# Reciprocals of the softmax sums by DMA and GpSimd instead of Ln and Exp on ScalarE

## What was changed

`LOOK` goes from 3 to 4, the exponentials' buffers from four to six, the `osb` buffers from two to three. ScalarE's part of `div` falls away. SyncE sends one row of each head's sums (partitions 0 and 64) to `sums`, 64 partitions of 16 elements; GpSimd adds the sink where there is one and raises to the power -1; SyncE writes that to `scrR` in DRAM and reads it back onto 128 partitions of `osb`; GpSimd multiplies as before. GpSimd's two parts are set `REC` and `DIV` steps after the unit's last PV. SyncE now follows the plan, so that stores and table loads stand between these transfers. The merge's wait for the products goes by token tile.

```diff
-LOOK = 3
+LOOK = 4
+NP = 6
+REC = (3, 3)
+DIV = (7, 9)
...
     for br in range(2):
         if br == 1:
             for t in range(NT):
+                later(2)
                 fillers([("ks", 0, t), ("qs", 0, t)] if t < 3 else [("ks", 0, t)])
...
-            if ended:
-                plan.append(("div", ended.pop(0)))
+            later(1)
...
                 if s.final:
-                    ended.append(s)
-        plan.append(("div", ended.pop(0)))
+                    ended.append((clock[0] + REC[br], "rec", s))
+                    ended.append((clock[0] + DIV[br], "div", s))
+    later(99)
...
         def p_tile(s):
-            return sqb[:, 2 * (s.no % 4):2 * (s.no % 4) + 2, 0:s.n]
+            n = 2 * (s.no % NP)
+            return sqb[:, n:n + 2, 0:s.n] if n < 8 else sqc[:, n - 8:n - 6, 0:s.n]
...
-                    if dc == 0 and t == 0:
-                        e.wait_ge(y_done, len(units))
+                    if dc == 0:
+                        e.wait_ge(y_done, len(units) - 4 + t)
...
-                elif what == "div":
-                    s = p[1]
-                    n = s.unit
...
-                    e.activation(rstd[:, n % 2, :], osb[:, n % 2, 1, :], AF.Ln, bias=add, scale=1.0).then_inc(o_ln, 1)
-                    e.wait_ge(o_ln, n + 1)
-                    e.activation(rstd[:, n % 2, :], rstd[:, n % 2, :], AF.Exp, scale=-1.0).then_inc(o_rec, 1)
...
+                elif what == "rec":
+                    s = p[1]
+                    n = s.unit
+                    part = sums[:, n % 2, :]
+                    e.wait_ge(d_sum, 16 * (n + 1))
+                    if s.br == 1:
+                        if n == 20:
+                            e.wait_ge(a_es, 1)
+                        e.tensor_tensor(part, part, es[0:64, s.c:s.c + 1].to_broadcast([64, 16]), ALU.add).then_inc(o_add, 1)
+                    if n == 0:
+                        e.wait_ge(v_set, 3)
+                    if s.br == 1:
+                        e.wait_ge(o_add, n - 19)
+                    e.tensor_tensor(part, part, minus[:], ALU.pow).then_inc(o_rec, 1)
                 elif what == "div":
                     s = p[1]
                     n = s.unit
-                    e.wait_ge(o_rec, n + 1)
+                    e.wait_ge(d_all[n % 2], 16 * (n // 2 + 1))
                     e.wait_ge(o_ev, n + 1)
-                    dst, o, r = yT[:, 4 * s.br + s.c, tsl(s.t)], osb[:, n % 2, 0, :], rstd[:, n % 2, :]
+                    dst, o, r = yT[:, 4 * s.br + s.c, tsl(s.t)], osb_of(n)[:, 0, :], osb_of(n)[:, 1, :]
...
+            def spread(n):
+
+                e.wait_ge(d_rec, 16 * (n + 1))
+                e.dma_start(out=osb_of(n)[:, 1, :], in_=scrR[n % 4].unsqueeze(1).to_broadcast([2, 64, 512])
+                            ).then_inc(d_all[n % 2], 16)
+
+            def reciprocals(n):
+
+                part = sums[:, n % 2, :]
+                e.wait_ge(o_ev, n + 1)
+                e.dma_start(out=part, in_=osb_of(n)[0:65:64, 1, :]).then_inc(d_sum, 16)
+                if waiting:
+                    spread(waiting.pop())
+                e.wait_ge(o_rec, n + 1)
+                e.dma_start(out=scrR[n % 4].rearrange("a (q n) -> (a q) n", n=16), in_=part).then_inc(d_rec, 16)
+                waiting.append(n)
...
+            for p in plan:
+                if p[0] == "PV" and p[1].final:
+                    reciprocals(p[1].unit)
+                    if p[1].br == 0 and p[1].c == 3 and p[1].t == 0:
+                        load_cs(0)
+                        load_cs(1)
+                elif p[0] == "div" and waiting == [p[1].unit]:
+                    spread(waiting.pop())
+                elif p[0] == "pj":
+                    key = p[1:]
+                    if key in stores and stores[key] > 4:
+                        store(key)
+                    if key == ("ks", 0, 4):
+                        change_over(4)
+                    if key in rope_no:
+                        n = rope_no[key]
+                        if key[0] == "ks":
+                            e.wait_ge(r_done, n + 1)
+                            change_over(key[2])
+                        load = cs_load(n) + 2
+                        if (n == len(ropes) - 1 or cs_load(n + 1) != cs_load(n)) and load < 16:
+                            e.wait_ge(r_done, n + 1)
+                            load_cs(load)
```

More of the change, by code:

```diff
@@ L140, in build @@
     scrX = nc.dram_tensor("scrX", [NT, 128, 4096], F32).ap()
+    scrR = nc.dram_tensor("scrR", [4, 2, 512], F32).ap()
     B = Banks()
@@ L315, in fillers, with later @@
             plan.append(("pj",) + key)
+    clock = [0]
+    def later(n):
+        clock[0] += n
+        for at in sorted((a for a in ended if a[0] <= clock[0]), key=lambda a: a[0]):
+            plan.append(at[1:])
+            ended.remove(at)
     for br in range(2):
@@ L404, in build @@
         s_full, l_full, p_full, p_free, k_full = sem("s_full"), sem("l_full"), sem("p_full"), sem("p_free"), sem("k_full")
-        o_full, o_ev, o_ln, o_rec, y_done = [sem(n) for n in ("o_full", "o_ev", "o_ln", "o_rec", "y_done")]
+        o_full, o_ev, o_add, o_rec, y_done = [sem(n) for n in ("o_full", "o_ev", "o_add", "o_rec", "y_done")]
+        d_sum, d_rec = sem("d_sum"), sem("d_rec")
+        d_all = [sem(f"d_all{i}") for i in range(2)]
         r_dve, r_mul, r_done = sem("r_dve"), sem("r_mul"), sem("r_done")
@@ L432, in build @@
         es = put("es", [128, 4], F32)
+        sums = put("sums", [64, 2, 16], F32)
+        minus = put("minus", [64, 16], F32)
         sqb = put("sqb", [128, NCH, 512], BF16)
@@ L459, in build @@
         kn = [put(f"kn{i}", [128, T], BF16, R0 + (87040, 61440)[i]) for i in range(2)]
-        osb = put("osb", [128, 2, 2, 512], F32, R0 + 66560)
+        osb = [put(f"osb{i}", [128, 2, 512], F32, R0 + (66560, 70656)[i])[:] for i in range(2)] + [rstd[:, 0:2, :]]
         kvst = [rstd[:, 2, :], put("kvst", [128, 512], F32, R0 + 74752)[:]]
         vst = [put(f"vst{i}", [128, 512], F32, R0 + (56320, 58368, 20480, 22528)[i]) for i in range(4)]
+        sqc = put("sqc", [128, 4, 512], BF16, R0 + 77824)
         band = put("band", [128, 3, TILE], BF16, R0 + 110592)
@@ L532, in p_tile, with osb_of @@
         def p_tile(s):
-            return sqb[:, 2 * (s.no % 4):2 * (s.no % 4) + 2, 0:s.n]
+            n = 2 * (s.no % NP)
+            return sqb[:, n:n + 2, 0:s.n] if n < 8 else sqc[:, n - 8:n - 6, 0:s.n]
         def l_tile(s):
             return tmpn[:, 2 * (s.bias_no % 2):2 * (s.bias_no % 2) + 2, 0:s.n]
+        def osb_of(n):
+            return osb[n % 3]
         def values(s, hh, blk):
@@ L879, in act @@
                     s = p[1]
-                    if s.no >= 4:
-                        old = steps[s.no - 4]
+                    if s.no == 0:
+                        e.activation(es[:], sinks, AF.Exp).then_inc(a_es, 1)
+                    if s.no >= NP:
+                        old = steps[s.no - NP]
                         if old.final:
@@ L930, in dve @@
             e.memset(one64[:], 1.0).then_inc(v_set, 1)
+            e.memset(minus[:], -1.0).then_inc(v_set, 1)
             e.wait_ge(d_prm, 16)
@@ L1061, in dve @@
                         e.wait_ge(d_spill[4], 16)
-                    if n >= 2:
-                        e.wait_ge(y_done, n - 1)
+                    if n >= 3:
+                        e.wait_ge(y_done, n - 2)
                     e.wait_ge(o_full, n + 1)
-                    e.tensor_copy(osb[:, n % 2], ps[:, 4:6, :]).then_inc(o_ev, 1)
+                    e.tensor_copy(osb_of(n), ps[:, 4:6, :]).then_inc(o_ev, 1)
                 elif what == "mg":
@@ L1240, in load_cs @@
                 e.dma_start(out=csT[:, load % 2].rearrange("p j n -> p (j n)"), in_=c_cs[load % 4]).then_inc(d_cs[load % 2], 16)
[L1242 to L1250, removed]
             def change_over(t):
@@ L1254, in change_over @@
                     e.dma_start(out=ks[hi:hi + 64, 1, tsl(t)], in_=ks[lo:lo + 64, 0, tsl(t)]).then_inc(d_dup[t], 16)
[L1256 to L1267, removed]
+            waiting = []
@@ new lines, in sp @@
+            for blk in range(16, 20):
+                store(("vn", 0, blk))
+            store(("kn", 0, 4))
+            for p in plan:
[21 more added lines that the diff above has]
+                            load_cs(load)
@@ L1416, in _prep @@
     cc, cx = f(c), f(c_ctx)
-    sinks = np.repeat(f(swa_sink)[0].reshape(4, 2).T, 64, axis=0)
+    sinks = np.tile(np.repeat(f(swa_sink)[0].reshape(4, 2).T, 32, axis=0), (2, 1))
     cnk, cnv, csk, csv = f(cache_na_k), f(cache_na_v), f(cache_swa_k), f(cache_swa_v)
```

## The program it belongs to

```python
# mixer A, latent tokens
p = softmax_f32(jnp.concatenate([nb_logits, ctx_logits], axis=-1))
out = (jnp.einsum('bhrqik,brikhd->brqhd', p_nb, v_blk)
       + jnp.einsum('bhrql,blhd->brqhd', p_ctx, cv))
...
# mixer B, latent tokens (axial_rope on q and k before)
p = softmax_f32(jnp.concatenate([band_logits, ctx_logits, sink_col], axis=-1))
out = (jnp.einsum('bkgnqj,bnjkd->bnqkgd', p_band, v_band)
       + jnp.einsum('bkgnql,blkd->bnqkgd', p_ctx, cv))
...
merged = jax.nn.sigmoid(g_na) * (y_na @ w_branch_na) + jax.nn.sigmoid(g_swa) * (y_swa @ w_branch_swa)
```

## Where the time went without the edit

| | us |
|---|---|
| median of the runs | 1898.98 |
| lowest run | 1898.67 |
| the profiled execution's own time | 1899.57 |
| span of its slowest core | 1898.0 |
| spans of all cores | 1890.7 to 1898.0 |
| PE busy in the span | 1792.7 (94%) |
| DVE busy | 1191.0 (63%) |
| ACT busy | 640.6 (34%) |
| POOL busy | 252.1 (13%) |
| a rotary table load (csT, 512 KB), issue to landing | 3.9 |
| a projection's 8 matmuls on PE, windowed branch | 1.83 |

### Its profile

One profiled execution on the slowest core, in us unless ns is written; L12 is line 12 of the kernel. 1 busy time (PEld: TensorE's weight loads), 2 busy tenths in 40 slices (PEclk: granted clock), 3 DMA queues, 4 the chain that ended last, 5 costly groups with the idle time before them and its releaser, 6 DMA issues.

```text
span 1898.0 us, 30909 instructions; the slowest of 8 cores (1890.7 to 1898.0 us)
## 1 busy us (share of the span) xinstructions
PE 1792.7 (94%) x10123; PEld 814.6 (43%) x10123; DVE 1191.0 (63%) x1710; ACT 640.6 (34%) x943; POOL 252.1 (13%) x249
## 2 busy tenths in 40 slices
PE   2799999999999999998998999999999999999996
PEld 1334444444444344444343444444444444444442
DVE  1387666666666945666774334457776666666688
ACT  2562111111113655665885222245511111111144
POOL 1000000000002300215572000023100000000033
PEclk7899999999999999999999999999999999999998
DMA  9942333432211544431224112061031111111114
GB/s 181 227 103 50 63 56 57 78 56 52 38 34 45 150 109 92 88 85 49 79 68 106 34 34 34 30 170 45 1 67 27 30 28 18 34 34 34 34 46 177
DMA packets 21784, 130.28 MB, mean 69 GB/s; under 512 B 2560, under 2 KB 3968, under 8 KB 12672
## 3 DMA queue, kind: packets, MB, share of 16 engines
q0 software_dynamic: 12672, 74.63, 22.8%
q1 hardware_dynamic: 8960, 53.68, 8.0%
HBM read 178.67 MB, written 23.59 MB: 107 GB/s over the span
## 4 chain that ended last, share of the span: by engine, by line
PE 85%; DVE 4%; DMA 3%; issue 3%; ACT 3%; POOL 1%; another core or an unknown queue 0%; DVEq 0%; ACTq 0%; POOLq 0%; SPq 0%
PE ps L613 39%; PE ps L566 20%; PE ps L629 19%; PE ps L763 3%; PE ps L718 2%; DMA ada<-w_ada 2%; ACT sqb L891 1%; DVE tmpn L1056 1%; DMA nv_na<-vst 1%; DMA wslot<-f1w 1%; DVE xT L992 1%; DVE xT L963 1%; DVE osb L1065 1%; PE ps L599 1%; PE ps L583 1%
## 5 line engine op out<-in xcount | busy, mean ns | idle before, releaser
L613 PE MATMUL ps<-hT,wslot 128*128 128x512 bf16 x3520 | 838.1, 381 | 12.4 <-ACT hT L852 8.5
L992 DVE SCALAR_TENSOR_TENSOR xT<-ps,scal,xT 128x512 f32<-128x512 f32 x880 | 619.3, 744 | 184.4 <-PE ps L629 183.3
L613 PEld LDWEIGHTS ps<-hT,wslot 128*128 128x128 bf16 x3520 | 345.3, 98 | 435.6 <-issue 25.2
L629 PE MATMUL ps<-actb,wslot 128*128 128x512 bf16 x1760 | 456.3, 380 | 10.5 <-DVE xT L992 4.4
L862 ACT ACTIVATE sgb<-ps 128x512 f32<-128x512 f32 x220 | 131.2, 596 | 803.2 <-PE ps L613 802.9
L629 PEld LDWEIGHTS ps<-actb,wslot 128*128 128x128 bf16 x1760 | 169.0, 98 | 224.3 <-issue 29.7
L981 DVE TENSOR_TENSOR actb<-ps,sgb 128x512 bf16<-128x512 f32 x220 | 152.1, 691 | 166.6 <-PE ps L613 152.3
L566 PE MATMUL ps<-hT,w_g 128*128 128x512 bf16 x640 | 145.6, 381 | 0.0
L1077 DVE TENSOR_TENSOR tmpn<-ps,tmpn 128x512 f32<-128x512 f32 x80 | 55.3, 692 | 121.1 <-PE ps L566 121.1
L891 ACT ACTIVATE sqb<-ps 128x1024 bf16<-128x1024 f32 (+1 forms) x128 | 120.4, 1007 | 9.7 <-PE ps L718 9.7
L852 ACT ACTIVATE hT<-tmpn,scal 128x512 bf16<-128x512 f32 x120 | 83.7, 718 | 80.8 <-DVE tmpn L969 80.5
(11 more groups left out here) (102 smaller groups left out, 1167.2 us busy)
## 6 DMA issues: line engine op xcount, KB each, us to landing
adas<-w_ada POOLq DMA_DIRECT2D x17, 1024.0 KB, 10.3
wslot<-f1w POOLq DMA_DIRECT2D x11, 1024.0 KB, 8.8
wslot<-f2w POOLq DMA_DIRECT2D x11, 1024.0 KB, 8.0
xT<-x_fm SPq DMA_DIRECT2D x5, 2048.0 KB, 17.6
scrX<-xT SPq DMA_DIRECT2D x5, 2048.0 KB, 7.4
xT<-scrX SPq DMA_DIRECT2D x5, 2048.0 KB, 13.2
csT<-c_cs SPq DMA_DIRECT2D x16, 512.0 KB, 3.9
y_fm<-xT SPq DMA_DIRECT2D x8, 1024.0 KB, 4.0
```

Of the source, the lines that this page charges most:

```text
L613: mm = e.matmul(banks[u.b], wv[:, c, j * 128:(j + 1) * 128], hT[:, c, tsl(t)], start=(c == 0), stop=(c == 7))
L629: mm = e.matmul(banks[u.b], wdv[:, j, dc * 128:(dc + 1) * 128], actb[k % 3][:, j, :], start=(j == 0), stop=(j == G - 1))
L992: e.scalar_tensor_tensor(xT[:, HOME[t], dc, :], banks[u.b], scal[:, ph, 2, dc, kind(t):kind(t) + 1], xT[:, HOME[t], dc, :], ALU.mult, ALU. ...
```

## Timing with the edit

The kernel now needs 9.9% more time.

The changed kernel takes 2087.36 us (median; 2085.82 to 2089.24) against 1898.97 us before: ratio 1.0995, 95% interval 1.0977 to 1.1012, 188 us slower. I had predicted 1891 us.

The account below looks back on a forecast made before the run. TensorE was taken to bound the kernel and its attention part; 10 us of gain against 2 to 3 us of loss at the passage left 7 to 8 us net, so 1891 us, between 1878 and 1903 us.

Parts of the forecast that it names:

- about 19 us of waits in attention: TensorE's waits from 740 to 1040 us, for rotary scratch, output copy and ScalarE: nearly all that can be won.
- The loss: At the passage to the windowed branch, GpSimd waits for spread rows behind 512 KB table loads: 2 to 3 us.
- The strongest counter-case: Transfers queue behind table loads; first scores wait 1 us in each of 20 windowed units: 1911 us, slower though within 2%.
- The gain of 10 us: In attention, ScalarE relieved of Ln and Exp: 3 us, 4 us and 3 us from three places, before the loss.
- last four units: Units without a projection in between, estimated at 5.5 us each instead of 6.2 us: 3 us gained.
- waits for ScalarE: TensorE's waits for ScalarE in attention: 4 us gained.
- small hold-ups: Small delays in the 16 other latent units: 3 us gained.
- lead of four steps: The fourth step of lead in attention gains little, as scores still have three slots; no size given.
- a chance of 0.03: Whole kernel slower by over 2%: chance 0.03, against 0.94 for within 2% and 0.03 for faster by over 2%.

## Looking back

### Why the prediction was wrong

The main cause, shown by runs: the round trip of the sums (copy out by DMA, reciprocal on GpSimd, write to DRAM, spread back onto 128 partitions) costs all of the 188 us. Without its transfers and without the power, the otherwise changed kernel took 0.9996 (0.9985 to 1.0006) of the time before. With it, each unit of the neighbourhood branch went power 2.8 us, write 2.1 us, spread 7.2 us, product 1.3 us, one after the other, some 13.8 us against 7.5 us before, as GpSimd held unit n's product ahead of unit n+1's power in its order. Putting the product behind that power gave back 70 us.

Point by point:

- That TensorE bounded the kernel and had only about 19 us of waits in attention was right: it capped the gain. It was no cap on the loss, and I weighed the two as if it were.
- The loss was put at 2 to 3 us, at the passage between the branches alone, where GpSimd would wait for spread rows behind table loads. This step failed, by the whole result. The passage lost 28 us, the neighbourhood branch 108 us and the windowed branch 50 us. I never added up the latency of one unit and set it against the unit's period, with GpSimd's order in the plan: power and product 3 and 7 steps behind a unit's last PV, the next unit's last PV 5 or 6 steps later. The diff had all of it. Setting the product 4 steps later gave back 70 us, with no instruction changed.
- I gave the spread no time of its own. Alone on the queues it took 6.9 to 7.2 us at a DMA share of 0.12, as of 2 of 16 engines; issued as two transfers, one for each head, it took 3.4 to 4.0 us, and that alone gave back 73 us. Later product and split together gave back 113 us: they shorten the same chain, so they don't add up.
- I gave the power no time either. It took 2.9 us for 64x16, where a multiplication of that shape took 0.25 us. A multiplication in its place, all else as changed, gave back 47.5 us. With the later product and the split spread in place it decided the windowed branch: 149.4 us with the power (1974.5 us in all), 115.4 us with a multiplication (1923.28 us). By the trace it did so as a hop of a chain on SyncE, which issued the next unit's sums only behind this unit's power and a table load; a unit took 8.9 us so, of which GpSimd's instructions filled 6.9 us.
- The strongest counter-case, transfers queueing behind the 512 KB table loads at 1 us a unit, 1911 us in all, named a real mechanism, and the trace has it in the windowed branch: with the later product and the split spread, 4 KB of sums behind a table load landed after 4.28 us, against 1.78 us without loads, on the chain that ended last. It was under-sized, and it left out GpSimd's bias and weight loads, behind which the same 4 KB took 15.6 us; these leave some 21 us in the neighbourhood branch. Both are readings of the trace: no run took a load away.
- The gain of 10 us (last four units, waits for ScalarE, small hold-ups) was nil, as the kernel without the round trip shows. The 4 us from TensorE's waits for ScalarE came as sized (5.6 to 1.7 us), but its waits for VectorE's copy rose from 6.7 to 13.1 us: ScalarE looked full in the windowed branch, yet after its relief it waited up to 3.2 us for scores, and the unit's end passed through VectorE's mask and copy. The neighbourhood branch won 7 us and the other two stages lost 10 us, part of it, by VectorE's order in the trace, from the very lead of four steps that I had called of little use; no run tried the lead alone.
- The range of 1878 to 1903 us rested on the terms that I could size from rows of before. The new ones, three transfers and an instruction that the kernel before doesn't have, had no row, and deserved a wide tail on the slow side instead of a chance of 0.03.

### What to carry to other kernels

When work moves off an engine into a round trip over other queues, write down one unit's latency hop by hop and the in-order position of each hop on every engine and queue, and compare with the unit's period; busy shares won't show it. If the second half of a trip stands ahead of the next unit's first half on the same engine, the latency is paid in full each time, however many buffers there are. The same holds for the queue that issues the transfers: what stands between two of them is paid too. And ask whether the relieved engine was the last to be waited for: here taking some 43 us of busy time off ScalarE, with a longer lead besides, was worth nothing.

### What the runs showed of the hardware that I had not expected

- GpSimd's power on 64x16 f32 took 2.89 to 2.94 us, a multiplication of the same tile 0.21 to 0.25 us: 16 elements a partition cost 2.7 us more.
- A transfer whose source is read as [2, 64, 512] ran at a DMA share of 0.12, as of 2 of 16 engines, and took 7 us for 256 KB; as two transfers of [64, 512] it took 3.4 to 4.0 us.
- A transfer of 4 KB landed in 1.7 to 1.8 us without loads beside it, in 4.3 us behind a 512 KB table load (DMA share 0.49), and in 7.7 and 15.6 us beside bias and weight loads (share 0.80 and 1.01).
- TensorE, left waiting in the changed kernel, ran at a mean granted clock of 0.77 and 0.78 in two windows that had 0.96 and 1.00 before, and was busy 41 us longer over the kernel for the same matmuls. Behind a wait of 6.6 us a pair of 128x512 matmuls took 0.64 us at a clock of 0.50; such a pair took 0.41 us once the clock was back at 1.00.
